# Two attention stages: a causal mask by an added product, rounding of the next head on another engine, scores issued across heads and query tiles

## What was changed

In the merged stage a one-row product adds -1e30 to the hidden corner of the scores, so that the rest of a diagonal pair is done in one piece. The rounding of the next head's keys, queries and values goes from VectorE to ScalarE (pairs 6, 9, 12 instead of 8, 10, 14). The first two scores of the next head are issued inside the last two pairs of the head before, the last chunk's output is turned inside the next head, and the mLSTM's steps are placed at other pairs. In the first attention the first two scores of the next query tile are issued in the last two key tiles of the one before, and the loads of queries wait for another semaphore.

```diff
 # first attention, TensorE
-                def tile(n, k, first=False):
-                    scores(n, k, 0)
-                    scores(n, k, 1)
+                def tile(n, k, first=False, last=False):
                     for j in range(J):
                         if j + 2 < J:
                             scores(n, k, j + 2)
+                        elif not last:
+                            scores(n + 1, 1 - k, j + 2 - J)
...
-                    pe.wait_ge(pv_done, n * J + J + 4)
-                    pe.sem_inc(q_free, 1)
 # first attention, GpSimd's loads of queries
-                        pool.wait_ge(q_free, 2 * i + k + 1)
+                        pool.wait_ge(pv_done, (2 * i + k - 1) * J + 4)
 # merged stage, VectorE
+                nc.vector.memset(near[:].bitcast(F32), 1.0)
+                nc.vector.memset(far[:, 0:64].bitcast(F32), 0.0)
+                nc.vector.memset(far[:, 64:P].bitcast(F32), -1e30)
...
-                        if diagonal:
-                            nc.vector.tensor_tensor(el[0:64, slot, 0:64], e[0:64, slot, 0:64], eh[0:64, slot, 0:64], ALU.subtract)
-                            nc.vector.tensor_tensor(el[:, slot, 64:width], e[:, slot, 64:width], eh[:, slot, 64:width], ALU.subtract).then_inc(el_done, 1)
-                        else:
-                            nc.vector.tensor_tensor(el[:, slot], e[:, slot], eh[:, slot], ALU.subtract).then_inc(el_done, 1)
+                        nc.vector.tensor_tensor(el[:, slot, 0:width], e[:, slot, 0:width], eh[:, slot, 0:width], ALU.subtract).then_inc(el_done, 1)
...
-                        if j in (8, 10, 14) and not last:
-                            high(h + 1, 1 - k, (8, 10, 14).index(j))
...
-                    take(h, CH - 1)
-                    divide(h, CH - 1)
+                        if j == 0 and not first:
+                            take(h - 1, CH - 1)
+                        if j == 4 and not first:
+                            divide(h - 1, CH - 1)
 # merged stage, ScalarE
+                def high(h, k, part):
+                    if part == 0:
+                        act.wait_ge(loaded, 64 * h + 64)
+                        if not (isinstance(h, int) and h < 2):
+                            act.wait_ge(pv_done, (h - 1) * J + 4)
+                        nc.scalar.copy(kh[:, k], kT[:])
+                    if part == 1:
+                        nc.scalar.copy(qh[:, k], qa[:])
+                    if part == 2:
+                        nc.scalar.copy(vh[:, k], va[:]).then_inc(high_done, 1)
...
-                        if diagonal:
-                            nc.scalar.activation(e[0:64, slot, 0:64], psS[slot][0:64, 0:64], ACT.Exp)
-                            nc.scalar.activation(eh[0:64, slot, 0:64], psS[slot][0:64, 0:64], ACT.Exp)
-                            nc.scalar.activation(e[:, slot, 64:width], psS[slot][:, 64:width], ACT.Exp)
-                            nc.scalar.activation(eh[:, slot, 64:width], psS[slot][:, 64:width], ACT.Exp).then_inc(e_done, 1)
+                        nc.scalar.activation(e[:, slot, 0:width], psS[slot][:, 0:width], ACT.Exp)
+                        nc.scalar.activation(eh[:, slot, 0:width], psS[slot][:, 0:width], ACT.Exp).then_inc(e_done, 1)
...
+                        if j in (6, 9, 12) and not last:
+                            high(h + 1, 1 - k, (6, 9, 12).index(j))
 # merged stage, TensorE
+                    nc.tensor.matmul(s, kh[:, k, keys], qh[:, k, queries], start=True, stop=False, skip_group_check=True)
+                    if diagonal:
+                        nc.tensor.matmul(psS[j % 4][:, 0:64], far[:], near[:], start=False, stop=False, skip_group_check=True)
...
                         if j + 2 < J:
-                            scores(j + 2)
+                            scores(h, k, j + 2)
+                        elif not last:
+                            scores(h + 1, 1 - k, j + 2 - J)
...
-                            if diagonal:
-                                nc.tensor.matmul(out[:, at:at + 64], v[0:64, k, kt], x[0:64, j % 4, 0:64],
-                                                 start=opens, stop=closes, skip_group_check=True)
-                                mm = nc.tensor.matmul(out[:, at + 64:QC], v[:, k, kt], x[:, j % 4, 64:width], start=False,
-                                                      stop=closes, skip_group_check=True)
+                        nc.tensor.matmul(out, vh[:, k, kt], eh[:, j % 4, 0:width], start=(kt == 0), stop=False, skip_group_check=True)
+                        nc.tensor.matmul(out, vl[:, k, kt], eh[:, j % 4, 0:width], start=False, stop=False, skip_group_check=True)
+                        pe.wait_ge(el_done, h * J + j + 1)
+                        nc.tensor.matmul(out, vh[:, k, kt], el[:, j % 4, 0:width], start=False, stop=closing,
+                                         skip_group_check=True).then_inc(pv_done, 1)
...
-                    pe.wait_ge(n_ready, b + 1)
-                    turn(CH - 1)
-                    pe.sem_inc(h_free, 1)
```

More of the change, by code:

```diff
@@ L960, in _, with load_q @@
             def _(pool):
-                with pool.Fori(0, NT // 2) as i:
-                    for k in range(2):
-                        at = (2 * i + k) * P
-                        pool.wait_ge(q_free, 2 * i + k + 1)
[L965 to L969, removed]
+                def load_q(n, k):
+                    at = n * P
+                    q = d["hT"][0:NQ * HD, bass.ds(at, P)].rearrange("(h c) s -> c h s", c=HD)
+                    for half in range(2):
+                        pool.dma_start(qq[half * HD:(half + 1) * HD, k], q).then_inc(q_loaded[k], 16)
+                    pool.dma_start(qa[0:HD, k], q).then_inc(q_loaded[k], 16)
+                    pool.dma_start(qa[HD:HD + 1, k], d["negm1"][:, bass.ds(at, P)].unsqueeze(0)).then_inc(q_loaded[k], 16)
+                for k in range(2):
+                    load_q(k, k)
+                with pool.Fori(1, NT // 2) as i:
+                    for k in range(2):
+                        pool.wait_ge(pv_done, (2 * i + k - 1) * J + 4)
+                        load_q(2 * i + k, k)
             @block.vector
@@ L1091, in tile @@
                                          start=False, stop=(kt == KT - 1)).then_inc(pv_done, 1)
-                    pe.wait_ge(pv_done, n * J + J + 4)
-                    pe.sem_inc(q_free, 1)
+                scores(0, 0, 0)
+                scores(0, 0, 1)
                 tile(0, 0, first=True)
@@ L1098, in _ @@
                     tile(2 * i + 2, 0)
-                tile(NT - 1, 1)
+                tile(NT - 1, 1, last=True)
                 turn(NT - 1, 1)
@@ L2299, in head @@
                         if j == 4 and not first:
+                            divide(h - 1, CH - 1)
+                        if j == 5 and not first:
                             normed(a - 1)
-                        if j == 7:
+                        if j == 9:
                             weighted_keys(a)
-                        if j == 9:
+                        if j == 12:
                             divide(h, 0)
-                        if j in (8, 10, 14) and not last:
-                            high(h + 1, 1 - k, (8, 10, 14).index(j))
-                        if j == 11:
+                        if j == 13:
                             within(a)
-                        if j == 12:
+                        if j == 14:
                             exponents(b)
-                        if j == 13:
+                        if j == 15:
                             from_state(a)
-                        if j == 15:
+                        if j == 17:
                             to_state(a)
-                        if j == 17:
-                            divide(h, 1)
                         if j == 18:
@@ L2319, in head @@
                         if j == 19:
+                            divide(h, 1)
+                        if j == 20:
                             total(a)
-                        if j == 20:
+                        if j == 21:
                             centred(a, first)
-                        if j == 23:
+                        if j == 24:
                             squares(a)
-                        if j == 25:
+                        if j == 26:
                             normed(a)
-                        if j == 27:
+                        if j == 28:
                             weighted_keys(b)
-                        if j == 29:
+                        if j == 31:
                             divide(h, 2)
-                        if j == 31:
+                        if j == 32:
                             within(b)
-                        if j == 32 and not last:
+                        if j == 33 and not last:
                             exponents(b + 1)
-                        if j == 33:
+                        if j == 34:
                             from_state(b)
-                        if j == 35:
+                        if j == 36:
```

(124 more changed lines are left out.)

42 lines of the change are left out of this document (13 added, 29 removed).

## The program it belongs to

```python
def gqa_block(q_blk, k, v):                       # first attention
    s = jnp.einsum('bkgqd,bksd->bkgqs', q_blk, k) * (HEAD_DIM ** -0.5)
    p = jax.nn.softmax(s, axis=-1)
    return jnp.einsum('bkgqs,bksd->bkgqd', p, v)

# second layer
attn_out = _mla_attention(q_nope, q_rope, k_nope, k_rope, v)
xc = jax.nn.silu(_causal_conv(x_m, conv_w[i], conv_b[i]))
...
hm = _mlstm_chunkwise(mq, mk, mv, ig, fg)
...
ml_out = (hm + ml_skip[i] * xc) * jax.nn.silu(z)
x = x + jnp.concatenate([attn_out, ml_out], axis=-1) @ w_o[i]
```

## The kernel as it stood

| what | us |
|---|---|
| median of three runs | 5127.49 |
| the profiled execution, its time | 5126.62 |
| its span | 5125.1 |
| first attention, 896 to 1598 us: TensorE busy, ScalarE, VectorE | 674.25, 585.71, 443.02 |
| its granted clock | 0.98 |
| merged stage, 2820 to 3595 us: TensorE busy, VectorE, ScalarE, GpSimd | 708.49, 586.09, 403.88, 403.96 |
| its granted clock | 0.88 |
| merged stage, one exponential on ScalarE: 128x512; 64x64 (median) | 0.598; 0.218 |
| merged stage, one rounding of 97x2048 on VectorE (median) | 1.210 |

### Profiler output for the unedited kernel

The page is one execution under the profiler, slowest core; times in us unless marked ns, Lnnn a source line. Parts: engine busy times, 40 slices in busy tenths (PEclk is TensorE's granted clock), DMA queues, the critical chain, the costliest instruction groups (busy, mean ns, idle before and its releaser), DMA issues. The chain is left out here.

```text
span 5125.1 us, 58779 instructions
## 1 busy us (share of the span) xinstructions
PE 4248.8 (83%) x19007; PEld 3072.8 (60%) x19029; DVE 2614.6 (51%) x3983; ACT 1788.0 (35%) x3704; POOL 971.4 (19%) x984
## 2 busy tenths in 40 slices
PE   6999885999997959976552989889787499999588
PEld 5887342666665848853001666667567377777466
DVE  4565897666664320023894688786325122222255
ACT  2221000888885222233100555555221011121355
POOL 0000300000000200000001455563000433333110
PEclk9999897999998979988555799888895799999799
DMA  3211502011112521124303223221441599999432
GB/s 119 66 57 54 146 20 49 17 25 25 25 25 103 171 102 59 65 80 113 76 12 71 60 56 78 66 51 40 159 149 65 210 366 362 367 367 367 168 125 91
DMA packets 246343, 592.59 MB, mean 116 GB/s; under 512 B 65347, under 2 KB 126857, under 8 KB 217277
## 3 DMA queue, kind: packets, MB, share of 16 engines
q1 hardware_dynamic: 194665, 312.95, 19.1%
q0 software_dynamic: 51552, 278.03, 15.3%
HBM read 463.95 MB, written 132.19 MB: 116 GB/s over the span
## 5 line engine op out<-in xcount | busy, mean ns | idle before, releaser
L1012 DVE TENSOR_TENSOR C_el<-C_e,C_eh 128x512 fp32r<-128x512 f32 (+1 forms) x544 | 373.3, 691 | 256.3 <-ACT C_eh L1044 254.5
L1043 ACT ACTIVATE C_e<-C_psS 128x512 f32<-128x512 f32 (+1 forms) x544 | 326.7, 601 | 152.1 <-PE C_psS L1064 120.9
L1044 ACT ACTIVATE C_eh<-C_psS 128x512 fp32r<-128x512 f32 (+1 forms) x544 | 322.9, 594 | 0.0
L656 DVE TENSOR_REDUCE B_mx<-B_ps 128x1 f32<-128x1024 f32 x256 | 296.5, 1216 | 21.6 <-PE B_ps L746 20.6
L2293 DVE TENSOR_TENSOR F_el<-F_e,F_eh 128x512 fp32r<-128x512 f32 x192 | 262.3, 1375 | 75.9 <-ACT F_eh L2426 74.3
L3082 DVE COPY X_xT<-X_psT 128x512 f32<-128x512 f32 x64 | 44.2, 691 | 487.8 <-PE X_psT L2980 487.8
L846 PE MATMUL M_ps<-M_kb,M_qb 96*128 96x512 bf16 (+2 forms) x320 | 147.3, 555 | 148.9 <-DVE M_mx L872 78.7
L337 PE MATMUL A_psG<-A_wh,A_uh 128*128 128x512 f32 (+1 forms) x656 | 252.0, 384 | 22.4 <-DVE A_late L447 8.0
L1063 PE MATMUL C_psS<-C_qs,C_kh 128*128 128x512 f32 (+1 forms) x544 | 221.0, 406 | 47.7 <-DVE C_qs L991 40.8
L338 PE MATMUL A_psG<-A_wl,A_uh 128*128 128x512 f32 (+1 forms) x656 | 249.2, 380 | 0.0
L339 PE MATMUL A_psG<-A_wh,A_ul 128*128 128x512 f32 (+1 forms) x656 | 248.7, 379 | 0.0
(11 more groups left out here) (513 smaller groups left out, 9951.1 us busy)
## 6 DMA issues: line engine op xcount, KB each, us to landing
y<-X_y SPq DMA_DIRECT2D x64, 512.0 KB, 4.2
F_xs<-xm SPq DMA_DIRECT2D x64, 256.0 KB, 3.3
A_late<-in_w_in SPq DMA_DIRECT2D x8, 1152.0 KB, 5.2
A_x<-in_x SPq DMA_DIRECT2D x16, 512.0 KB, 4.5
gates<-A_late SPq DMA_DIRECT2D x16, 512.0 KB, 2.7
C_qq<-hT POOLq DMA_DIRECT2D x32, 256.0 KB, 4.4
O_mixed<-attn SPq DMA_DIRECT2D x32, 256.0 KB, 3.6
O_gt<-gates SPq DMA_DIRECT2D x16, 512.0 KB, 4.7
```

The lines of the kernel that those rows point to most:

```text
L656: nc.vector.reduce_max(mx[:, u // 2, u % 2:u % 2 + 1], ps[u % 2][:], AX_X).then_inc(m_done, 1)
L1012: nc.vector.tensor_tensor(el[0:rows, slot], e[0:rows, slot], eh[0:rows, slot], ALU.subtract).then_inc(el_done, 1)
L1043: nc.scalar.activation(e[0:rows, slot], psS[slot][0:rows], ACT.Exp)
L1044: nc.scalar.activation(eh[0:rows, slot], psS[slot][0:rows], ACT.Exp).then_inc(e_done, 1)
```

## On the chip

The kernel now needs 1.6% less time.

The changed kernel takes 5052.98 us, the median of four runs (5044.26 to 5056.32), beside 5132.23 us for the kernel before over its four runs. The ratio is 0.9837, with a 95% interval of 0.981 to 0.9865. The forecast was 5023 us: about three quarters of the forecast gain came (79 of 104 us).

A forecast was written before the change was run, and what follows sets the result against it. TensorE was taken to bound the kernel in both stages. From 5127 us, 80 for the merged stage (60 + 35 - 15) and 24 for the first attention came off: 5023 us, between 4985 and 5065.

The forecast's parts named there:

- the forecast 80 us: Merged stage: total gain, from 60 us for merged diagonals and 35 us for carried scores, less 15 us.
- 60 us for merging: Merged stage, diagonal tiles: merging saves 0.87 us per tile, the added one-row product costs 0.33; 7.5 us per head, 60 in all.
- 35 for the seams: Seven seams between heads: carried scores return waits of about 1.9 us and most of 3.3 us lost to clock; 5 us each.
- 15 us off: Merged stage: deduction for ScalarE's three copies per head and for waits on VectorE's remainders while GpSimd works beside it.
- The feared outcome: ScalarE's copies and remainders stop TensorE so often that half clock spreads: over 13 us per head, 5145 us; slower, chance 0.03.
- the fear: Merged stage: ScalarE's three copies per head, about 1.9 us each, fall on tiles where it also copies projections.
- 24 us were forecast: First attention, 15 seams between query tiles: 17.0 us at the remainder and 6.9 us at the next scores come back.

## Review

### Why the gain came, and why a quarter of it did not

**Main cause.** The kernel became 1.6% faster because TensorE, which bounds both stages, has less to do and fewer breaks: the first attention became 23 to 29 us shorter (703.6 or 697.4 us in two traces before, 674.5 after) and the merged stage 50.3 us. The merged stage gave 50 instead of the forecast 80 us because its work was cut by 86.1 us (TensorE busy 711.7 to 625.6 us) while its idle time rose by 35.8 us. Part of the freed time is waited out once per head, at a stretch that GpSimd paces. That the total still lies only 30 us from the forecast is in part luck: of the terms forecast for the merged stage, 60 us for merging and 35 for the seams gave 24.9 and nothing measurable when each was undone alone, and some 25 us came that the forecast had no term for.

**Merging the diagonals: the mechanism was right, the value of it on the path was not.** The forecast took 0.52 us for a pair of products of 64 rows and 448 columns against 0.23 for a whole one, and 0.33 us for the added one-row product, and summed to 60 us for the stage. With the diagonals alone put back in two pieces, TensorE's busy time rose by 66.6 us, so the price of the work was near the mark, though the one-row product costs about 0.4 us (0.36 to 0.42) and not 0.33; busy time also holds what the clock does, and so is no pure count of work. But the stage grew by only 24.9 us and the kernel took 5077 instead of 5053 us. The step that failed is the one from "TensorE saves this" to "the stage saves this": 41.7 of the 66.6 us turned into idle time, 34.6 of them within each head's stretch from its first scores to the end of the low parts. The gap around a product of 64 or of one row fits the Trainium skill, "TensorEngine Tiling (Array Packing)", section Key Properties, which says that changing the tiling mode drains the engine; that these narrow operands are such a change is an inference, and the trace shows only the gaps.

**Where it turned idle.** Once per head GpSimd runs a chain that begins when VectorE has divided the last chunk of the head before: store, the mLSTM's tail, the convolution, and the low parts of the next head, 32.8 us in one head of the changed kernel, and 32.4 to 33.2 us in six. In the kernel before, GpSimd stood 4.4 us or more ahead of the low parts of each head, waiting for the rounding, so it was ahead of the rest; now it never waits there. Three kernels bear this out. With ScalarE's sigmoid three pairs later its wait for the convolution stopped holding up exponentials, yet the stage took 735.6 us instead of 737.1, because TensorE's wait for the remainder rose from 80.9 to 92.9 us. With the two first scores of each head put back to the head's start it took 734.6 us. With the rounding back on VectorE it took 739.4 us. Three different changes ahead of or beside the stop, and the stage does not move by more than 2.5 us. That it is this chain and nothing else is not shown to the last: no kernel made the chain shorter and kept the low parts' own work.

**The stop itself.** While the three subtractions of the low parts run (4.5, 4.5 and 2.4 us), one remainder of VectorE (the difference between an exponential and its rounded form), 0.69 us by itself, takes 10.67 us; TensorE stands 9.6 us and then runs at the lower of its two clock levels, 1.2 instead of 2.4 GHz (a product of 512 columns takes 0.43 us from start to start instead of 0.23). Left out for six heads, the low parts gave back 65.4 us, 10.9 per head; in the kernel before, 54.5 us, 9.1 per head. So by the traces the change made the stop dearer by 11 us at most, and by the whole times not at all (1.3% of either kernel), although TensorE's plain idle time in the stretches of the low parts had doubled, from 35.1 to 76.2 us over seven heads: before, more of the price was paid in slow products. Leaving the low parts out took 20.6 us off TensorE's busy time and 33.9 off its idle time there, against 6.9 and 58.5 after the change. The forecast named this wait and took 15 us off for it together with ScalarE's copies, which was too little, and it did not ask whether GpSimd's chain would become the pace. The Trainium skill, "SBUF — State Buffer", section Who interferes with whom, says that a VectorE instruction with two SBUF inputs contends with a GpSimd instruction that reads SBUF and that the loser blocks for the whole instruction; the trace agrees for the remainder, and so does, on the other side, a product of VectorE that reads one of its inputs from PSUM: with waits between the low parts it took its 0.41 us while one of them ran. It differs in one point: the remainder stood not for one of GpSimd's instructions but for all three.

**The seams between heads: the slow clock was there, the cause and the worth given to it were wrong.** The forecast gave 35 us to carrying the scores over the seven seams: TensorE drains there, waits 1.9 us, and then runs at a clock of 0.52. In the trace before, the clock falls ahead of the drain at six of the seven seams, within the last, narrow pieces of the diagonals: the 64-column products go from 0.24 to 0.31 us at 3015.05, and TensorE's wait ends at 3017.46. After the change the clock at all seven seams is 0.96 to 1.00. But with the scores begun at the head's start again it was still full at four of them and 0.62 to 0.89 at the others, and the stage took 734.6 us instead of 737.1; and with the diagonals in two pieces and the scores carried over it was 0.96 to 1.00. So the failed step is that carrying the scores gives 35 us back: in the changed kernel it gives nothing measurable. With the diagonals in two pieces, which leaves the carried scores, the moved rounding and the new positions, the stage was 25.4 us shorter than before. Neither the carried scores nor the rounding was worth anything when undone singly, which points at the positions, among them the last chunk's output turned in the next head, and at a start in which the first convolution is waited for 5.1 instead of 10.3 us. That is argued and not shown: both were undone only in the kernel with merged diagonals, where GpSimd's chain can hide what they cost, and the positions were not tried alone.

**The feared outcome did not come.** The forecast's way to a slower kernel, 5145 us, was that TensorE stops so often that the half clock spreads. The clock averaged 0.88 over the merged stage, against 0.87 before: it rose at the seams and fell behind the longer stops.

**ScalarE's copies: the price was right, the fear was not.** A copy of 2048 columns was put at 1.9 us and took 1.92. Putting them back on VectorE changed nothing that can be measured (5054.85 us). ScalarE's new waits came from standing in order for GpSimd's convolution.

**The first attention: near in size, partly for another reason.** 24 us were forecast from 17.0 us of waits for the remainder and 6.9 us ahead of the next scores; 23 to 29 us came. The 17.0 us are there unchanged, so they did not belong to the seam: the step that took them for its price failed, and that the size still fits is luck. What went are 6.9 and 3.5 us of idle time and 18.2 us of busy time for the same products (675.1 to 656.9 us): behind seven of the 15 seams the clock had fallen, and the stage's granted clock was 0.98 before and 1.00 after. In another trace of the same code, that of the kernel before with low parts left out, it fell behind three of the 15, TensorE was busy for 668.7 us and the stage took 697.4 us; against that one, 12 us of busy time went.

### What to carry to other kernels

Ahead of a forecast, find for each helper engine the chain that must run once per round, and compare its length with the time that the bounding engine needs for the same stretch after the change; what is saved within that stretch can turn into idle time. A wait seen near a seam need not belong to the seam: look at which pair or tile the waiting instruction belongs to. Look at the products just ahead of a wait before the wait is blamed for a slow clock. And count TensorE's idle time and its clock together, as the wait after each low part showed, where 21 us less idle time came back as 21 us more busy time.

### What the runs showed of the hardware that was not expected

- GpSimd's instructions issued back to back held off one VectorE instruction with two SBUF inputs over all three of them (10.67 us for 0.69); in each of the seven heads in which low parts are made it took 10.65 us or more. With GpSimd waiting for the end of each before the next, VectorE got in after the first (3.89 us). In the kernel before it also got in between them, without such waits (4.3 and 5.0 us); what decides this was not settled.
- A one-row product of 64 columns between products of 97 rows took about 0.4 us of TensorE's time (0.36 to 0.42), and a 64-row product of 64 columns 0.17 us plus a longer gap after its neighbour: 0.35 us from the start of the 448-column product to the next, where a whole one of 512 takes 0.23.
- In the kernel before, TensorE's clock fell at six of seven seams 0.6 to 2.7 us before TensorE ran dry, within the last, narrow products of the diagonals. Its last wait ahead of that had ended some 9 to 13 us earlier (2.28 us, ending at 3005.43, in the head looked at). Whether that wait, the narrow products or something else lowered the clock is open.
